# One stage of a decoder step rebuilt: how the state-space mixer of a hybrid layer makes its exponents, places its sample states and shares its products among the engines

## The chip, the cores and the metric

One core of a Trainium2 chip runs the whole kernel. The metric is device microseconds of one execution: the median of three runs before the change is 2999.56 us (2996.31 to 3002.37). The engines are named as the profile names them: PE is TensorE's matmul side and PEld its weight load, DVE is VectorE, ACT is ScalarE, POOL is GpSimd, SP is the queue that issues the DMAs. TensorE's clock has two levels, 1.2 and 2.4 GHz; the profile gives the granted clock of a stretch as a share of the higher one.

## What is computed

The reference is one inference step of a two-layer decoder trunk for a prompt of 1024 rows and 8 samples of 4 rows (32 rows), all in fp32. The layers are a retention and sparse-attention mixer, a pooling and state-space mixer, and a SwiGLU block behind each. The change touches only the second mixer's last stage: the pooling matmuls, and the state-space recurrence ("SSD") of 8 heads of 64 with states of 128, in chunks of 128 rows:

```python
def step(h, inp):                      # one chunk; h: the state that is carried from chunk to chunk
    xc, dtc, ac, bc, cc = inp          # x, step sizes, a = dt * A, and the B and C vectors
    cs = jnp.cumsum(ac, axis=1)
    seg = cs[:, :, None, :] - cs[:, None, :, :]
    lm = jnp.exp(jnp.where(causal[None, :, :, None], seg, -jnp.inf))
    sc = jnp.einsum('bihn,bjhn->bijh', cc, bc) * lm * dtc[:, None, :, :]
    y = jnp.einsum('bijh,bjhp->bihp', sc, xc) + jnp.einsum('bihn,bhpn->bihp', cc, h) * jnp.exp(cs)[..., None]
    w_end = jnp.exp(cs[:, -1:, :] - cs) * dtc
    h_new = h * jnp.exp(cs[:, -1, :])[:, :, None, None] + jnp.einsum('bjhn,bjhp,bjh->bhpn', bc, xc, w_end)
    return h_new, y
```

To y a skip term D * x is added, it is multiplied by a gate (silu of z), and each half of 256 columns is divided by its root mean square and multiplied by a gain. The prompt starts from a zero state. Each of the 8 samples starts from a state that is read from memory, and its new state (512 x 128 numbers) is written out.

## The kernel before, in words

The stages of the program run one after the other, with a barrier of all engines between two of them. The stage in question is `stage_ssd` (L2877). Inside it each engine has its own list of instructions, written out by hand; an engine takes its list strictly in order, and semaphores (`wait_ge`, `then_inc`) hold it where another engine's result or a free buffer is needed. PSUM has 8 banks of 128 x 512 fp32, named `g.ps[:, bank, :]`.

Time is cut into TILES = 9 chunks: 8 of the prompt (128 rows) and a last one with the 32 sample rows. In order, the stage does this:

1. **Sums of a.** PE (L3006 to L3016) makes the running sums of `a` by rows and by chunk, and a second time with heads on the partitions (L3014, 8 matmuls, and L3016). DVE (L3187 to L3204) copies them out and splits the head-wise ones into two fp32r parts, high and low (L3197, L3201). ACT takes the exponentials (L3137 to L3140).
2. **Pooling matmuls** (`mix`, L3029 and L3031): four groups of four matmuls, each group placed by one ACT instruction (L3145).
3. **Sample states in.** 8 loads of 256 KB (L2944); PE turns each by 4 transposes (L3044), DVE copies it to the tile `hs` (L3210), which lies in `g.ht`, printed as `ht_odd`. Two slots and two banks take turns.
4. **The chunk loop** (c = 0 to 8). POOL lays the split sums of chunk c+1 on a diagonal (`diagonal`, L2977, two products of 8 x 1024) and weights x for the state (`ends`, L2986). PE's `sums` (L3060, L3062) adds, per half of four heads, a mask (identity times causal table) and the two spread parts, in fp32r, into two banks that alternate by chunk. ACT makes 8 exponentials of 128 x 128 with a bias per partition (L3155) into `ee`. PE's `pairs` (L3070) makes C·B; DVE multiplies `ee` by it (`weight`, L3227). PE then makes the product with x (L3104, 8 matmuls of 64 columns, "made" below), the carried part C·h (L3087) and the state's update (L3091). DVE weights x by the step size (`steps`, L3217), scales and adds the state (L3238, L3239), scales the carried part (L3247), adds the parts (L3249, L3254), multiplies by the gate (L3255) and sums the squares (L3258). POOL makes the skip term (L3000). The last chunk takes its carried part from the 8 sample states, by 32 matmul instructions (L3098).
5. **Sample states out**, one after the other: DVE masks the weighted x by sample (L3264) and scales the state (L3266), PE makes the update (L3116), DVE adds it (L3268), PE turns the result (L3123), ACT copies it out (L3165), SP stores it (L2950). The prompt's state is turned first (L3110). SP also loads `xt` back, 8 pieces of 528 KB (L2946), after the sample loads.
6. **Root and gain.** One square root on ACT (L3167, with a table load), a reciprocal on DVE (L3272); then per chunk DVE multiplies (L3275), PE turns (L3130, 4 transposes), and ACT places the result with the gain as scale (L3171, 4 instructions of 128 x 128).

Of the kernel before, what the change touches and what calls it, by code (L numbers as in the profile page):

```python
# [63 lines left out]
def rows(t):  # L64

    return P if t < SMP else NS
# [2810 lines left out]
def stage_ssd(g):  # L2877
# [6 lines left out]
    spread_done, decay, weighted, xs, xs_w = (g.sem(f"sd_{n}") for n in ("spread", "decay", "weighted", "xs", "xs_w"))  # L2884
    made, state, chain = g.sem("sd_made"), g.sem("sd_state"), g.sem("sd_chain")
    st_in, st_turned, st_placed = g.slot_sems("sd_st_in", 2), g.sem("sd_st_turned"), g.sem("sd_st_placed")
    s_laid, s_xw, s_up, s_new = (g.sem(f"sd_s_{n}") for n in ("laid", "xw", "up", "new"))
    tables_ready, cum_high, cum_split, negative = (g.sem(f"sd_{n}") for n in
                                                   ("tables", "cum_high", "cum_split", "negative"))
    products, updated, y_read, skipped = (g.sem(f"sd_{n}") for n in ("products", "updated", "y_read", "skipped"))  # L2890
    diag_made, w_ready = g.sem("sd_diag_made"), g.sem("sd_w_ready")
# [3 lines left out]
    with ExitStack() as st:  # L2895
# [9 lines left out]
        turned_off = g.xb[:, 0:BT, :].rearrange("p m n -> p (m n)")  # L2905
        ee = turned_off[:, 0:2 * SH * P].rearrange("p (s h i) -> p s h i", s=2, h=SH)
        csth, cstl = (g.over(f"sd_cst_{part}", "od_xb", 2 * SH * P + n * T, [SH, T], F32R)
                      for n, part in enumerate(("high", "low")))
        dgh = g.room(st, "sd_diag_high", [SH, SH, P], F32R)
        dgl = g.room(st, "sd_diag_low", [SH, SH, P], F32R)  # L2910
        onesr = g.room(st, "sd_ones", [SH, P], F32R)
# [7 lines left out]
        h0 = g.room(st, "sd_h", [P, 512])  # L2919

        hs = g.ht[:, 4:8, :].rearrange("p k n -> p (k n)")[:, 0:NB * 512].rearrange("p (b n) -> p b n", b=NB)
        nat = g.room(st, "sd_nat", [P, 2, 4, SN])
        cz = g.room(st, "sd_cz", [P, 2, NB, NS])
        gains = g.room(st, "sd_gains", [P, 4])
        rs = g.room(st, "sd_rs", [P, TILES * 2])
# [9 lines left out]
        @block.sync  # L2935
        def _(sp):
            sp.dma_start(pw[:, :, :], g.ins["pool_w"][0].rearrange("g c d -> c g d")).then_inc(mix_in, 16)
            with nc.allow_non_contiguous_dma("vectors of 512 across the partitions"):
                sp.dma_start(pool_scale[:, :], g.ins["pool_scale"][0].rearrange("(g p) -> p g", p=P)).then_inc(mix_in, 16)
                sp.dma_start(gains[:, :], g.ins["ssm_norm"][0].rearrange("(k p) -> p k", p=P)).then_inc(small_in, 16)  # L2940
            for b in range(NB):
                if b >= 2:
                    sp.wait_ge(st_turned, b - 1)
                sp.dma_start(nat[:, b % 2, :, :], state_rows[b].rearrange("(c p) n -> p c n", p=P)).then_inc(st_in[b % 2], 16)  # L2944
            for k in range(KD):
                sp.dma_start(g.xt[:, k, :], g.xt_spill[:, k, :]).then_inc(x_in, 16)  # L2946
            for n in range(NB + 1):
                sp.wait_ge(o_copied, n + 1)
                dst = g.outs["ssm_prompt"][0, 0].rearrange("h p n -> (h p) n") if n == 0 else out_rows[n - 1]
                sp.dma_start(dst.rearrange("(c p) n -> p c n", p=P), nat[:, n % 2, :, :]).then_inc(o_stored[n % 2], 16)  # L2950
# [5 lines left out]
        def _(pool):  # L2956
            pool.tensor_tensor(ab[:, :, :], spread(a[0:NS, SMP, :], 0, NB), spread(g.c("seq_of")[0:NS, :], 1, SH),
# [3 lines left out]

            pool.tensor_copy(onesr[:, :], g.c("ones")[0:SH, :])
# [3 lines left out]
            for q in range(2):  # L2966
                pool.tensor_tensor(cz[:, q, :, :], spread(g.xb[:, CT + q, SEQ:T], 0, NB),
                                   g.c("col_seq").rearrange("p (b t) -> p b t", b=NB), ALU.mult).then_inc(s_laid, 1)
            pool.wait_ge(cum_split, 1)
            own = ident[0:SH, 0:SH]  # L2970

            def diagonal(c):
                n = rows(c)
                if c >= 1:
                    pool.wait_ge(spread_done, c)
                for to, part in ((dgh, csth), (dgl, cstl)):
                    last = pool.tensor_tensor(to[:, :, 0:n], spread(part[:, c * P:c * P + n].bitcast(F32), 0, SH),  # L2977
                                              spread(own, 1, n), ALU.mult)
                last.then_inc(diag_made, 1)

            def ends(c):

                n = rows(c)
                if c >= 2:
                    pool.wait_ge(updated, c - 1)
                pool.tensor_tensor(heads(xw[0:n, c % 2, :]), heads(g.xtm[0:n, c, :]), spread(wend[0:n, c, :], 1, SP),  # L2986
# [325 lines left out]
```

## Time and profile before

| what | value |
|---|---|
| median of three runs | 2999.56 us |
| profiled execution: its own time, its span | 2997.13 us, 2995.4 us |
| PE busy, whole span | 2842.6 us (95%) |
| DVE, ACT, POOL busy | 1511.2, 713.4, 357.5 us |
| mean granted TensorE clock | 0.964 |

The span runs from the first to the last instruction; the profiled execution's own time holds 1.73 us more. Of the 40 slices of the page PE is busy in nine tenths or more in nearly all; the exceptions are the start and the slices around the stage in question, where the clock row also drops to 6.

### The profile page before, as it was taken

How to read it: one execution, taken by the hardware profiler on the slowest of the kernel's cores; microseconds unless marked ns; L12 is line 12 of the kernel's file. 1: busy time of each engine (PE TensorE's matmuls, PEld its weight loads, DVE VectorE, ACT ScalarE, POOL GpSimd, SP SyncE). 2: the span in 40 equal slices, each digit the busy share in tenths (PEclk: the TensorE clock that was granted, in tenths of full speed). 3: DMA queues.
4: the chain of work that ended last, by engine and by line, in shares of the span. 5: the costliest groups of instructions: out<-in, count | busy, mean ns of one | idle time of the engine just before them, and what ended most of it. 6: DMA issues, size and time to landing. Idle time of an engine off the chain costs nothing. (4 is left out here: it accounts for less than half of the span.)

```text
span 2995.4 us, 39248 instructions
## 1 busy us (share of the span) xinstructions
PE 2842.6 (95%) x16521; PEld 2613.5 (87%) x16521; DVE 1511.2 (50%) x1989; ACT 713.4 (24%) x1335; POOL 357.5 (12%) x343
## 2 busy tenths in 40 slices
PE   6989999988889999999999999887899999999998
PEld 6967787766389999999999999754899999999998
DVE  4589887874035333333433675375353333334344
ACT  4433232543132111111111322222321111111110
POOL 2357134131300000000000000060000000000000
PEclk8999999999999999999999999966999999999999
DMA  5024354041341112111111211111211121111111
GB/s 179 16 84 123 110 145 140 21 150 33 109 129 36 43 43 62 45 42 42 42 42 57 84 42 47 35 67 32 71 36 43 43 63 43 43 43 43 43 57 59
DMA packets 226321, 193.55 MB, mean 65 GB/s; under 512 B 23067, under 2 KB 185135, under 8 KB 226025
## 3 DMA queue, kind: packets, MB, share of 16 engines
q1 hardware_dynamic: 218577, 168.94, 18.9%
q0 software_dynamic: 7584, 22.30, 2.3%
q8 instruction: 121, 1.98, 0.3%
q14 instruction: 39, 0.32, 0.0%
HBM read 155.33 MB, written 35.73 MB: 64 GB/s over the span
## 5 line engine op out<-in xcount | busy, mean ns | idle before, releaser
L2239 DVE TENSOR_TENSOR xt<-ps,xt 128x1056 f32<-128x1056 f32 x176 | 220.9, 1256 | 185.5 <-PE ps L1973 185.5
L2084 PE MATMUL ps<-ffn_high,f_whG 128*128 128x352 f32 x1056 | 228.6, 324 | 4.9 <-PEq L1801 3.5
L2084 PE MATMUL ps<-ffn_high,f_whU 128*128 128x352 f32 x1056 | 228.4, 324 | 0.0
L2084 PE MATMUL ps<-ffn_high,f_wlU 128*128 128x352 f32 x1056 | 227.6, 323 | 0.0
L2084 PE MATMUL ps<-ffn_high,f_wlG 128*128 128x352 f32 x1056 | 227.5, 323 | 0.0
L2084 PE MATMUL ps<-ffn_low,f_whU 128*128 128x352 f32 x1056 | 227.4, 323 | 0.0
L2084 PE MATMUL ps<-ffn_low,f_whG 128*128 128x352 f32 x1056 | 225.3, 323 | 0.0
L1121 PE MATMUL ps<-pe_wh,even_high 128*128 128x512 f32 (+1 forms) x504 | 204.8, 406 | 12.1 <-POOL pe_wl L822 12.1
L1973 PE MATMUL ps<-f_hidh,f_whD 128*128 128x352 f32 x960 | 207.8, 324 | 0.6 <-DVE xt L2239 0.6
L1973 PE MATMUL ps<-f_hidh,f_wlD 128*128 128x352 f32 x960 | 206.9, 323 | 0.0
L1973 PE MATMUL ps<-f_hidl,f_whD 128*128 128x352 f32 x960 | 206.7, 323 | 0.0
L1122 PE MATMUL ps<-pe_wl,even_high 128*128 128x512 f32 (+1 forms) x504 | 199.9, 397 | 0.0
L1123 PE MATMUL ps<-pe_wh,even_low 128*128 128x512 f32 (+1 forms) x504 | 199.1, 395 | 0.0
L2084 PEld LDWEIGHTS ps<-ffn_high,f_whG 128*128 128x128 f32 x1056 | 179.7, 189 | 6.0 <-issue 6.0
L2084 PEld LDWEIGHTS ps<-ffn_high,f_wlU 128*128 128x128 f32 x1056 | 181.3, 188 | 0.0
L2084 PEld LDWEIGHTS ps<-ffn_high,f_wlG 128*128 128x128 f32 x1056 | 181.2, 188 | 0.0
L2084 PEld LDWEIGHTS ps<-ffn_high,f_whU 128*128 128x128 f32 x1056 | 179.9, 189 | 0.0
L2084 PEld LDWEIGHTS ps<-ffn_low,f_whU 128*128 128x128 f32 x1056 | 179.3, 188 | 0.0
L2084 PEld LDWEIGHTS ps<-ffn_low,f_whG 128*128 128x128 f32 x1056 | 178.9, 188 | 0.0
L678 DVE MAX8 pe_best<-score 128x8 f32<-128x512 f32 (+5 forms) x192 | 171.0, 891 | 5.4
L686 DVE MATCH_REPLACE8 score<-pe_best,score 128x512 f32<-128x512 f32 (+5 forms) x192 | 168.2, 876 | 0.0
L1973 PEld LDWEIGHTS ps<-f_hidh,f_wlD 128*128 128x128 f32 x960 | 164.9, 188 | 0.0
(515 smaller groups left out, 5033.2 us busy)
## 6 DMA issues: line engine op xcount, KB each, us to landing
pe_raw<-in_w_in_even_dram SPq DMA_DIRECT2D x56, 256.0 KB, 3.3
ht_even<-in_w_gate_dram SPq DMA_DIRECT2D x22, 512.0 KB, 5.1
ht_even<-in_w_up_dram SPq DMA_DIRECT2D x22, 512.0 KB, 6.3
ht_even<-in_w_down_dram SPq DMA_DIRECT2D x22, 512.0 KB, 3.9
ht_odd<-in_w_gate_dram SPq DMA_DIRECT2D x22, 512.0 KB, 5.1
ht_odd<-in_w_up_dram SPq DMA_DIRECT2D x22, 512.0 KB, 5.9
ht_odd<-in_w_down_dram SPq DMA_DIRECT2D x22, 512.0 KB, 3.9
xt_spill<-xt SPq DMA_DIRECT2D x16, 528.0 KB, 6.2
```

The lines of the kernel that those rows point to most:

```text
L678: dve.max(top, area).then_inc(found, 1)
L686: dve.match_replace(area, top, area, TAKEN).then_inc(replaced, 1)
L1121: pe.matmul(to, high, wh[:, s % WS, :], start=(k == 0), stop=False)
L1122: pe.matmul(to, high, wl[:, s % WS, :], start=False, stop=False)
L1123: last = pe.matmul(to, low, wh[:, s % WS, :], start=False, stop=(k == KD - 1))
L1973: last = pe.matmul(g.ps[0:out_rows, b0 + c, 0:THIRD], lhs, rhs[:, c * THIRD:(c + 1) * THIRD], start=(first and n == 0), stop=(final and n ...
L2084: last = pe.matmul(g.ps[:, (0 if kind == "G" else 3) + c, 0:THIRD], lhs[kind][:, k * P:(k + 1) * P], rhs[:, k, c * THIRD:(c + 1) * THIRD], ...
L2239: dve.tensor_tensor(xv, g.ps[:, 3 * (m % 2):3 * (m % 2) + 3, 0:THIRD], xv, ALU.add).then_inc(added, 1)
```

## The change

It rewrites the lists of all five engines in `stage_ssd`; what is computed stays.

- **Exponents.** The head-wise sums (L3014, L3016), their split (L3197, L3201) and the diagonals on POOL (L2977) go. ACT scales the triangle of ones ("upper") by `a`, one 128 x 128 instruction per head and chunk (`ramps`), and PE adds them up with a matrix of ones, an fp32 matmul of 512 columns per half, on top of the same mask matmul. The two banks no longer alternate by chunk: half 0 is bank 0, half 1 bank 1.
- **Sample states.** Turning a state in, its scaling, update, turning out, copy and store move from steps 3 and 5 into iteration c of the chunk loop (sample c in, sample c-1 out). The scaling reads the turned state straight from PSUM (`st_scaled`); ACT places the copy that the last chunk needs (`st_placed`). The mask by sample is put on B once (`bz`) instead of on x 8 times.
- **Products.** POOL takes `steps`, the sum of the carried part and the skip term ("joined") and the gate; ACT takes the squares, with an accumulated sum. DVE keeps the operations that read PSUM, and the state's scaling.
- **Order.** PE makes `sums(0)` ahead of the pooling matmuls, and `pairs(c+1)` after made(c). SP loads `xt` back right after the first two sample loads.
- **End.** The gain becomes a row on all partitions and goes into DVE's instruction (two per chunk); ACT copies 128 x 512 at once.

The core of the diff (removed bodies stand above in the kernel before):

```diff
         def _(sp):
+            load(0)
+            load(1)
+            sp.dma_start(gains[:, :], g.ins["ssm_norm"][0].partition_broadcast(P)).then_inc(small_in, 16)
             for k in range(KD):
                 sp.dma_start(g.xt[:, k, :], g.xt_spill[:, k, :]).then_inc(x_in, 16)
+            for c in range(NB):
+                if c >= 1:
+                    store(c - 1)
+                if c + 2 < NB:
+                    sp.wait_ge(st_turned, c + 1)
+                    load(c + 2)
+            store(NB - 1)
+            store(NB)
...
         def _(pool):
...
             for c in range(TILES):
                 n = rows(c)
+                if c + 1 < SMP:
+                    scale_ends(c + 1)
                 if c + 1 < TILES:
-                    diagonal(c + 1)
-                    ends(c + 1)
+                    scale_steps(c + 1)
+                if c >= 1:
+                    pool.wait_ge(carried, c)
+                    pool.wait_ge(skipped, c + 1)
+                    pool.tensor_tensor(g.xtm[0:n, c, :], g.xtm[0:n, c, :], t1[0:n, :], ALU.add).then_inc(joined, 1)
+                if c + 1 < TILES:
+                    skip(c + 1)
...
+                pool.wait_ge(y_sum, c + 1)
+                pool.tensor_tensor(g.xtm[:, c, :], g.xtm[:, c, :], g.z[:, c, :], ALU.mult).then_inc(gated, 1)
...
         def _(pe):
+            def sums(c):
+                n = rows(c)
+                for half in range(2):
+                    pe.wait_ge(ramped, 2 * c + half + 1)
+                    if c >= 1:
+                        pe.wait_ge(decay, 2 * c + half - 1)
+                    to = g.ps[0:n, half, 0:4 * n]
+                    pe.matmul(to, causalr[:, :] if c < SMP else newr[:, :], spread(identr[0:n, 0:n], 0, 4),
+                              start=True, stop=False)
+                    pe.matmul(to, g.c("ones")[0:n, 0:n], ramp[0:n, half, :, 0:n], start=False, stop=True
+                              ).then_inc(spread_done, 1)
...
+            pe.wait_ge(tables_ready, 1)
             sums(0)
+            for m in range(4):
+                mix(m)
+            pe.wait_ge(mix_placed, 3)
             pairs(0)
             for c in range(TILES):
...
                 if c + 1 < TILES:
                     sums(c + 1)
                 if c >= 1:
+                    turn_out(c - 1)
                 if c < SMP:
+                    turn_in(c)
                     if c >= 1:
+                        pe.wait_ge(state, c)
...
                     last.then_inc(updated, 1)
+                    update_sample(c)
...
                 pe.wait_ge(weighted, c + 1)
+                pe.wait_ge(xs, c + 1)
+                if c >= 1:
+                    pe.wait_ge(y_sum, c)
                 for h in range(SH):
                     last = pe.matmul(g.ps[0:n, 3, h * SP:(h + 1) * SP], ee[0:n, c % 2, h, 0:n],
                                      xd[0:n, c % 2, h * SP:(h + 1) * SP], start=True, stop=True)
                 last.then_inc(made, 1)
+                if c + 1 < TILES:
+                    pairs(c + 1)
...
         def _(act):
+            ramps(0)
...
+            decays(0)
...
+            ramps(1)
             for c in range(TILES):
+                if c >= 1:
+                    copy_out(c - 1)
+                if c + 1 < TILES:
+                    decays(c + 1)
+                if c < SMP:
+                    act.wait_ge(st_scaled, c + 1)
+                    act.copy(hs[:, c, :], g.ps[:, 6, :]).then_inc(st_placed, 1)
+                if c + 2 < TILES:
+                    ramps(c + 2)
+                if c >= 1:
+                    squares(c - 1)
+            copy_out(NB)
+            squares(TILES - 1)
...
         def _(dve):
...
             for c in range(TILES):
+                if c >= 1:
+                    dve.tensor_tensor(heads(t1[0:n, :]), heads(g.ps[0:n, 4, :]), spread(ex[0:n, c, :], 1, SP), ALU.mult
+                                      ).then_inc(carried, 1)
                 if c < SMP:
+                    dve.tensor_tensor(heads(hn[:, c % 2, :]), heads(g.ps[:, 6, :]), spread(eend_s[:, c, :], 1, SP), ALU.mult
+                                      ).then_inc(st_scaled, 1)
                     dve.wait_ge(updated, c + 1)
...
                 dve.wait_ge(made, c + 1)
+                dve.tensor_tensor(g.xtm[0:n, c, :], g.ps[0:n, 3, :], g.xtm[0:n, c, :], ALU.add).then_inc(y_sum, 1)
+                if c < SMP:
+                    dve.tensor_tensor(hn[:, c % 2, :], g.ps[:, 7, :], hn[:, c % 2, :], ALU.add).then_inc(s_new, 1)
                 if c + 1 < TILES:
                     weight(c + 1)
```

The new lists hold these waits: `turn_out(c-1)` waits for s_new(c-1) and turns into bank 7; `turn_in(c)` waits for load c and for st_placed(c-1), and turns into bank 6; `update_sample(c)` waits until state c-1 is copied out of bank 7 (the first one for `bz`, s_split), and has two matmuls there. `ramps(c)` waits, per half, for `sums(c-1)`; `decays(c)`, per half, for `sums(c)`. `squares` waits for the gate and has two Squares of 128 x 256 with an accumulated sum. On DVE the carried part waits for crossed(c), at which PE has made C·h, and for joined(c-1), `st_scaled` for the state turned in, y_sum for made(c) and joined(c), s_new for the sample's update. On POOL `scale_steps(c+1)` waits for made(c-1), `scale_ends(c+1)` for updated(c-1). Behind the loop DVE waits for all squares, and has two instructions per chunk with `scalar=rs`, `in1=gains`.

## Rows read from the trace of the kernel before

**Rows 1.** The stage cut in eight stretches: busy time per engine, clock, DMA

```profile
core 0: us, PE busy (x) PEld busy (x) DVE busy (x) ACT busy (x) POOL busy (x), PEclk, DMA share, GB/s
1921.20:1929.40 8.20, 4.42 (x28) 2.88 (x28) 3.56 (x12) 1.28 (x1) 2.67 (x10) 0.61 0.39 96
1929.40:1939.30 9.90, 9.88 (x34) 6.72 (x35) 1.94 (x2) 4.13 (x7) 4.69 (x3) 0.81 0.01 2
1939.30:1953.70 14.40, 7.28 (x32) 4.60 (x30) 5.52 (x9) 1.14 (x1) 0.00 (x0) 0.64 0.55 172
1953.70:1971.50 17.80, 15.01 (x41) 9.98 (x41) 3.37 (x6) 4.34 (x16) 11.93 (x8) 0.50 0.49 192
1971.50:2038.30 66.80, 57.42 (x238) 43.73 (x237) 61.82 (x84) 14.49 (x56) 39.44 (x25) 0.72 0.00 1
2038.30:2048.20 9.90, 8.07 (x49) 4.42 (x50) 3.85 (x9) 0.00 (x0) 0.00 (x0) 1.00 0.01 2
2048.20:2083.00 34.80, 24.36 (x64) 14.55 (x64) 16.91 (x33) 4.68 (x8) 0.00 (x0) 0.56 0.21 60
2083.00:2098.80 15.80, 10.04 (x40) 7.07 (x40) 5.93 (x12) 11.49 (x39) 0.00 (x0) 0.50 0.06 17
```

**Rows 2.** Waits of the stage: who waited for whom, us in total, times, longest

```profile
DVE ht_odd L3268 <- PE ps L3116: 17.6, 8, 2.3
```

**Rows 3.** Single lines on DVE: duration ns lowest/median/highest

```profile
L3255 DVE TENSOR_TENSOR od_xtm<-od_xtm,od_z x9: 691/693/2269, 1974.1 to 2050.4; 128x512 f32<-128x512 f32 x9
...
L3239 DVE TENSOR_TENSOR sd_h<-ps,sd_h x7: 691/692/694, 1981.2 to 2037.2; 128x512 f32<-128x512 f32 x7
...
L3227 DVE TENSOR_TENSOR od_xb<-od_xb,ps x9: 407/1220/1222, 1959.9 to 2038.3; 128x1024 f32<-128x1024 f32 x8, 32x256 f32<-32x256 f32 x1
```

**Rows 4.** PE in order of time: start us, us; runs of equal instructions merged

```profile
1939.09 0.63 PE L3044 MATMUL ps<-cst,sd_nat 128*128 128x128 f32 x4
...
1944.02 1.11 PE L3044 MATMUL ps<-cst,sd_nat 128*128 128x128 f32 x4 [1.00 <-DMA sd_nat<-in_state_ssm_dram]
...
1967.93 3.52 PE L3104 MATMUL ps<-sd_xd,od_xb 128*128 128x64 f32 x16
...
1973.06 0.80 PE L3060 MATMUL ps<-sd_ident,sd_causal 128*128 128x512 f32 x1
...
1974.93 2.08 PE L3087 MATMUL ps<-sd_h,od_xb 128*128 128x256 f32 x4
...
1998.80 1.90 PE L3104 MATMUL ps<-sd_xd,od_xb 128*128 128x64 f32 x16
2000.50 0.47 PE L3060 MATMUL ps<-sd_ident,sd_causal 128*128 128x512 f32 x1
...
2003.95 1.14 PE L3087 MATMUL ps<-sd_h,od_xb 128*128 128x256 f32 x4 [1.24 <-DVE sd_t L3249]
...
2089.91 2.12 PE L3130 MATMUL ps<-cst,od_xtm 128*128 128x128 f32 x8 [0.47 <-DVE od_xtm L3275]
```

**Rows 5.** Group of another stage: fp32 matmuls of 512 columns: busy us, mean ns

```profile
L1544 PE MATMUL ps<-kt,qt 128*128 128x512 f32 x48 | 24.6, 594 | 0.0
```

**Rows 6.** Groups on ACT, shapes apart, the last two from the first stage

```profile
L3155 ACT ACTIVATE od_xb<-ps,sd_ncs 128x128 f32<-128x128 f32 x64 | 17.4, 382 | 66.8 <-PE ps L3062 66.8
...
L3165 ACT COPY sd_nat<-ps 128x512 f32<-128x512 f32 x9 | 5.3, 585 | 47.7 <-PE ps L3123 30.8 <-PE ps L3110 16.9
...
L3167 ACT ACT_TABLE_LOAD x1 | 1.3, 1283 | 0.0
...
L365 ACT ACTIVATE n_waste<-x_rows 128x1024 f32<-128x1024 f32 x8 | 8.6, 1071 | 0.0
...
L365 ACT ACTIVATION_READ_ACCUMULATOR n_waste<-x_rows 128x1 f32 x8 | 1.6, 204 | 0.0
```

**Rows 7.** Single lines on POOL: duration ns lowest/median/highest

```profile
L2986 POOL TENSOR_TENSOR sd_xw<-od_xtm,sd_wend x9: 1032/1480/1541, 1933.1 to 2026.8; 128x512 f32<-128x512 f32 x8, 32x512 f32<-32x512 f32 x1
...
L2977 POOL TENSOR_TENSOR sd_diag_high<-sd_cst_high,cst x9: 604/1886/1887, 1929.3 to 2022.5; 8x1024 fp32r<-8x1024 f32 x8, 8x256 fp32r<-8x256 f32 x1
```

More of the change, by code:

```diff
@@ L3135, in _, with ramps, decays, copy_out @@
         def _(act):
+            def ramps(c):
+                n = rows(c)
+                steps = g.c("upper") if c < SMP else g.c("upper_s")[0:NS, :]
+                for half in range(2):
+                    if c >= 1:
+                        act.wait_ge(spread_done, 2 * c + half - 1)
+                    for h in range(4):
+                        col = 4 * half + h
+                        last = act.activation(ramp[0:n, half, h, 0:n], steps, ACT.Copy, scale=a[0:n, c, col:col + 1])
+                    last.then_inc(ramped, 1)
+            def decays(c):
+                n = rows(c)
+                if c >= 2:
+                    act.wait_ge(made, c - 1)
+                for half in range(2):
+                    act.wait_ge(spread_done, 2 * c + half + 1)
+                    for h in range(4):
+                        col = 4 * half + h
+                        last = act.activation(ee[0:n, c % 2, col, 0:n], g.ps[0:n, half, h * n:(h + 1) * n], ACT.Exp,
+                                              bias=ncs[0:n, c, col:col + 1])
+                    last.then_inc(decay, 1)
+            def copy_out(n):
+                act.wait_ge(o_turned, n + 1)
+                if n >= 2:
+                    act.wait_ge(o_stored[n % 2], 16 * (n // 2))
+                act.copy(nat_out[:, n % 2, :], g.ps[:, 7 if n < NB else 6, :]).then_inc(o_copied, 1)
+            def squares(c):
+                act.wait_ge(gated, c + 1)
+                for q in range(2):
+                    part = slice(q * 256, (q + 1) * 256)
+                    last = act.activation(g.z[:, c, part], g.xtm[:, c, part], ACT.Square,
+                                          accum_out=rs[:, 2 * c + q:2 * c + q + 1])
+                last.then_inc(squared, 1)
+            ramps(0)
             act.wait_ge(cum_ready, 1)
@@ L3169, in _ @@
                 act.wait_ge(y_turned, t + 1)
-                for m in range(4):
-                    last = act.activation(g.ht[:, 4 + m, t * P:t * P + rows(t)], g.ps[:, 2 + t % 2, m * P:m * P + rows(t)],
-                                          ACT.Copy, scale=gains[:, m:m + 1])
-                last.then_inc(y_placed, 1)
+                act.copy(g.ht[:, 4:8, t * P:t * P + rows(t)],
+                         g.ps[:, 2 + t % 2, :].rearrange("p (k i) -> p k i", k=4)[:, :, 0:rows(t)]).then_inc(y_placed, 1)
         @block.vector
```

331 lines of the change are left out of this document (136 added, 195 removed).

## The prediction, made before the change was run

> **What bounds the kernel now.** I read the windows of the stage first, then its waits, then single lines. The change lies in one stage of 177.6 us, the sum of the eight stretches [rows 1]; outside it nothing is edited, so the rest counts as unchanged. In the stage no engine is the bound throughout. The first four stretches (8.2 + 9.9 + 14.4 + 17.8 = 50.3 us) reach to the end of the first "made": in the third PE is busy 7.28 of 14.40 us and POOL and ACT hardly, since loads, transposes and copies of the sample states take turns. In the fifth, the seven chunks to 2038.3, DVE is busy 61.82 of 66.80 us: DVE is the bound there, 9.5 us a chunk, while the clock is 0.72. In the seventh (34.8 us) eight sample states pass through DVE, PE and ACT one by one: the longest wait, DVE for the update's matmul, is paid 8 times, 17.6 us [rows 2]. The last stretch (15.8 us) is root and gain, at 0.50.
>
> Why DVE takes 9.5 us a chunk is seen in its lines: an operation with two SBUF inputs has a median of 0.69 us but goes up to 2.27, while those with one input in PSUM stay within 0.69 and 1.22 whatever POOL does [rows 3]. So the long ones come from POOL's work beside them, not from size.
>
> **The change, part by part.** I forecast which engine sets an iteration of the new loop, then add head, last chunk and tail.
>
> *PE, one iteration, high level.* Made 1.7 us (next start 2000.50 minus 1998.80); carried part and state update 1.14 each, and the sample's update of the same 256 columns 1.14 too; turning a state in and one out 0.63 each; pairs, half the columns, 0.57 (an estimate from 1.14); the sums of two halves, each the mask at 0.47 [rows 4] and an fp32 matmul of 512 columns in two instructions of 24.6 / 48 = 0.51 [rows 5], together 2 x 1.49 = 2.98. Sum 9.9 us. These runs overlap by some tenths where they touch, so 9.0 is the low end.
>
> *PE, low level.* Made 3.52, three times 2.08, two times 1.11, pairs 1.04, sums 2 x (0.80 + 2 x 1.02) = 5.68, where 1.02 is twice the 0.51 [rows 4, 5]: 18.7 us.
>
> *DVE.* Five operations of 512 columns that read PSUM, one state scaling in SBUF, one weight: 6 x 0.69 + 1.22 = 5.4; the one with two SBUF inputs may lose up to 2.27 - 0.69 = 1.6 [rows 3]. At most 7.0.
>
> *POOL.* Diagonals go (2 x 1.89); five products and sums of 512 columns come to 5.2 at 1.03 each, 7.7 at 1.54 [rows 7].
>
> *ACT.* Eight exponentials 8 x 0.272 = 2.17 (17.4 / 64); eight ramps are not shown. They have a scale per partition in place of a bias and read SBUF; I bound them by 0.27 and, from 1.071 us for 1024 columns [rows 6], by nothing above 0.4, and take 0.27, the row of the same shape: 2.17. Two copies at 0.585; two squares of 256 columns, 0.39 each between those two rows, each with a 0.204 read of the accumulator. Sum 6.7 us.
>
> So PE is the longest, and DVE's 9.5 gives way to PE's 9.9. One closed ring is near it: C·h of chunk c frees DVE to scale (0.69), then to scale the state (0.69), ACT places it (0.585) and only then makes the ramps (2.17), PE their second half (1.5), two turns (1.26) and the next C·h (1.14): 8.0, with a tenth (an estimate) for each of eight hand-overs 8.9. It stays under 9.9, so a delay of a us on ACT or DVE would show.
>
> *The level.* In the old loop PE was held up by DVE each chunk (1.24 us at 2003.95, [rows 4]) and its clock fell and rose, 0.72 on average [rows 1]. In the new one I find no such wait at the high level: sums and pairs cover y_sum, s_new and weight (0.69 + 0.69 + 1.22 = 2.6 against 3.5). I take 10.4 us, the 9.9 and half a us for what is left of waits and low stretches: 7 x 10.4 = 72.8 against 66.8, a **loss of 6.0**.
>
> A rule speaks against it. The row first: while PE does nothing but transposes, 2.12 us for eight, the clock stays at 0.50 to the end, with PE busy 10.04 of 15.80 us [rows 1, 4]; two sets of transposes now come into each iteration. The Trainium skill, TensorE: Matmul & The Clock Gate, Part 4, says that transposes do not count as a busy array in the way that matmuls do. By the row the 1.26 us of them, between longer matmuls, cost what they take; by the rule an iteration could drop to the low price, which is a rival below.
>
> *Head.* The head-wise sums and their split go. ACT makes the first half of ramps(0) in 4 x 0.27 = 1.1 us; sums(0) ends, at the low level, 5.7 later, near 1928. The pooling matmuls had 9.9 us at 0.81 [rows 1]; they now come with PE already at work, and I take 9.0: 1937. ACT places the last group (1.1, as for 1024 columns) and makes ramps(1), first half 1.1: 1939.2. PE then has sums(1) 2.98, a turn 0.63, two updates 2.28 and made 1.7: 1946.8, so the head is 25.6 us against 50.3, **24.7 gained**. The new product `bz` (32 x 2048) isn't shown: by 8 x 1024 at 1.89 it takes 3.8, by 512 columns at 1.03 it takes 4.1 [rows 7]; from the last pooling matmul that ends at 1941.1, before its matmul at 1943.9. If POOL were held by 3 us more it would cost 0.2.
>
> *Moved DMAs.* SP now issues the eight loads of `xt` behind sample loads 0 and 1. In the old order they fell together with the first chunk, at 192 GB/s and a share of 0.49 [rows 1], and held nobody. Load 2 queues behind them, but is needed two iterations later. On SP, store c-1 stands ahead of load c+2; it waits for ACT's copy in iteration c, and the load has more than an iteration left. On POOL the gate's wait for y_sum holds the next scale_ends, scale_steps and joined; the first that DVE needs is joined, some 6 us later. I cost these at nothing; without that cover a late load would show as PE waiting for a DMA.
>
> *Last chunk.* y_sum and s_new of chunk 7, with hand-overs 1.6; turn 0.63; PE's 8.07 for the sample states' C·h and made, at 1.00 [rows 1]; turning the prompt's state 0.63: 10.9 against 9.9, **1.0 lost**.
>
> *Tail.* The two stretches of 34.8 + 15.8 = 50.6 become: carried part, joined and y_sum end 1.0 behind made; gate 1.1; squares 1.2; a table load of 1.28 [rows 6]; scaling, root and reciprocal of 18 columns 0.7 together, and the first gain 0.8 (both estimates below the 0.69 of 512 columns each, with hand-overs); nine tiles at PE's 2.12 / 2 = 1.06 [rows 4], 9.5; a copy 0.6. Sum 16.2; **34.4 gained**. At the high level nine tiles go with DVE, 0.75 each, 2.8 less.
>
> *Sum.* 24.7 - 6.0 - 1.0 + 34.4 = 52.1 us; the profiled execution's 2997.13 becomes 2945.0. The median of the runs, 2999.56, lies 2.4 above that execution; I add it: **2947 us**.
>
> **The rivals.**
>
> *The clock stays as unsteady as in the old loop.* At 0.72 on average PE is at the low level for 56% of the time; with 9.9 and 18.7 that gives 1 / (0.44 / 9.9 + 0.56 / 18.7) = 13.5 us an iteration, 21.7 more in seven: 2969. For it: the ring of 8.9 leaves little slack, transposes come in, and made and the mask kept their form. Against it: the idle time in which the clock fell was DVE's, which is gone. Chance 0.15.
>
> *The clock stays low from head to last chunk.* Each iteration then costs 18.7, the pooling 15 instead of 9, the last chunk 17: 31.6 + 130.9 + 17 + 16.2 = 195.7 against 177.6, 18 more than before: 3018, slower. It decides from (177.6 - 31.6 - 17 - 16.2) / 7 = 16.1 us an iteration on. For it: 17.8 us at 0.50 with PE busy 15.01 [rows 1]. Against it: 0.81 and 1.00 in the stretches with fp32 matmuls of 256 and more columns, of which an iteration now has more than half its time. Chance 0.05.
>
> *Squares beside exponentials need table loads.* No row shows Square next to Exp; the only ones run by themselves [rows 6]. Two loads of 1.28 an iteration bring ACT to 9.3 and the ring to at most 9.9: 0 to 1.0 an iteration, 2947 to 2954. The Trainium skill, ScalarE: Activation LUTs, section on what a table load costs, gives about 2.66 us for each switch, drain included; by that ACT would have 12.0 an iteration, and the sum would be some 11 us higher, 2958. Chance 0.06.
>
> **How the numbers follow.** Forecast 0.70, its own range 2935 to 2956 (9.0 to 11.5 an iteration, tail at either level); unsteady clock 0.15; tables 0.06; low clock 0.05; 0.04 for a head and a loop still shorter than 2934. The range that holds 8 in 10 takes in the forecast, the tables and the unsteady clock at its price: 2934 to 2969. A measurement of this kernel tells about 0.2%, 6 us, from no change. Faster by more: 0.94; within: 0.01; slower by more: 0.05, the low clock.
>
> **What would show it.** Right: made(0) ends within 27 us of the stage's start; iterations of 9 to 11.5 us with PE busy in nearly all of them, clock above 0.85; DVE busy under 7 us in each, no line with a PSUM input above its 0.69 or 1.22; no loop of sample states behind the last chunk; some 16 us from the last made to the next stage. Wrong: PE waiting for ACT's ramps or copies in each iteration (the ring), table loads inside the loop, a clock near 0.7, or transposes that wait for a load.

## The result, and the profile after

The changed kernel takes **2926.0 us** (median of 4, 2925.6 to 2927.6) against 2998.4 of the kernel before (2996.3 to 3002.4): ratio 0.9758, 95% interval 0.9741 to 0.9775, 2.4% faster. The forecast was 2947, its range began at 2934: the sign was right, but the time lies below the range, with a gain of 72 us where 52 were summed. The profiled execution took 2926.16 us (span 2924.3, clock 0.982).

The windows of the stage, cut after the ends of "made" as the steps of the prediction were (columns as in [rows 1]):

```profile
core 0: us, PE busy (x) PEld busy (x) DVE busy (x) ACT busy (x) POOL busy (x), PEclk, DMA share, GB/s
1920.90:1928.30 7.40, 7.31 (x22) 4.70 (x23) 1.17 (x8) 6.72 (x21) 4.51 (x10) 0.64 0.72 183
1928.30:1943.80 15.50, 13.63 (x67) 9.56 (x65) 2.61 (x3) 12.10 (x29) 7.75 (x6) 1.00 0.71 277
1943.80:2000.80 57.00, 57.00 (x326) 43.56 (x326) 39.84 (x50) 40.78 (x146) 41.67 (x35) 1.00 0.20 56
2000.80:2014.20 13.40, 12.26 (x60) 6.36 (x59) 2.27 (x4) 1.97 (x6) 1.94 (x2) 0.75 0.07 20
2014.20:2028.40 14.20, 6.86 (x39) 5.22 (x36) 8.34 (x21) 7.16 (x15) 1.84 (x2) 0.76 0.06 19
```

The stage takes 107.4 us (to 2028.3) instead of 177.6; what follows it takes 896.0 instead of 896.6, and it begins at 1920.9 instead of 1921.2, so the gain lies in the stage. Head 22.9 (forecast 25.6), seven chunks 57.0 (72.8), last chunk 13.4 (10.9), tail 14.2 (16.2). In the loop PE is busy for 57.00 of 57.00 us at a granted clock of 1.00, no other engine for more than 42: the bound has gone from DVE to PE, as forecast, but at another price. The last of the seven iterations, whose sums are of the 32 sample rows, takes 7.25, the others 8.27. PE in order of time, as in [rows 4], one iteration and then the last chunk:

```profile
1950.18 2.00 PE L3152 MATMUL ps<-sd_xd,od_xb 128*128 128x64 f32 x16
1952.02 0.66 PE L3074 MATMUL ps<-od_xb 128*128 128x128 f32 x4
1952.43 0.48 PE L3050 MATMUL ps<-sd_ident,sd_causal 128*128 128x512 f32 x1
1952.75 1.02 PE L3052 MATMUL ps<-od_xb,cst 128*128 128x512 f32 x2
1953.20 0.80 PE L3050 MATMUL ps<-sd_ident,sd_causal 128*128 128x512 f32 x1
1953.84 1.02 PE L3052 MATMUL ps<-od_xb,cst 128*128 128x512 f32 x2
1954.70 0.60 PE L3102 MATMUL ps<-cst,od_xb 128*128 128x128 f32 x4
1955.13 0.60 PE L3085 MATMUL ps<-cst,sd_nat 128*128 128x128 f32 x4
1955.57 1.03 PE L3125 MATMUL ps<-sd_h,od_xb 128*128 128x256 f32 x4
1956.43 1.03 PE L3130 MATMUL ps<-sd_xw,od_btm 128*128 128x256 f32 x4
1957.39 1.12 PE L3095 MATMUL ps<-sd_xws,od_up 32*128 32x256 f32 x4
1958.45 2.00 PE L3152 MATMUL ps<-sd_xd,od_xb 128*128 128x64 f32 x16
...
2002.14 1.11 PE L3102 MATMUL ps<-cst,od_xb 128*128 128x128 f32 x4 [1.14 <-DVE od_xb L3305]
2003.18 9.55 PE L3140 MATMUL ps<-ht_odd,sd_cz 128*32 128x256 f32 x32
```

From one made to the next are 8.27 us, though the durations in between add up to 10.4: by the rows each run is still ending when the next has begun (1.03 long, but the next starts 0.86 later). The profile models the ends of matmuls, so a run's price in a stream is the distance between starts. In the last chunk PE stands 1.14 us for s_new, and then the turn and the first part of the sample product run at the low level (0.50 from 2002.1 to 2008.0). DVE's groups in the loop (busy us, mean ns | idle before, and for whom):

```profile
L3292 DVE TENSOR_TENSOR sd_h<-sd_h,sd_eend 128x512 f32<-128x512 f32 x7 | 9.6, 1378 | 0.0
L3282 DVE TENSOR_TENSOR sd_t<-ps,sd_exp 128x512 f32<-128x512 f32 x7 | 4.8, 691 | 13.0 <-PE ps L3125 13.0
```

DVE now waits for PE, 1.9 us a chunk. As in [rows 3], operations that read PSUM keep 0.69, and the one with two SBUF inputs is stretched. ACT in the tail, in order of time:

```profile
2016.93 0.42 ACT L3204 ACTIVATE od_z<-od_xtm 128x256 f32<-128x256 f32 x1 [3.00 <-POOL od_xtm L3028]
...
2017.86 1.28 ACT L3238 ACT_TABLE_LOAD   x1
```

The load is Sqrt's; there is none between the exponentials and squares of the loop.

### The profile page after: what moved, and what is told of

Its sections match the earlier page's. It is cut to its first block and busy times, and to the rows that moved or that the text cites. A ratio compares the mean times of both kernels' runs of the same rounds, so it can differ in the third digit from the quotient of the medians.

```text
span 2924.3 us, 39257 instructions
## 1 busy us (share of the span) xinstructions
PE 2802.4 (96%) x16503; PEld 2587.7 (88%) x16503; DVE 1461.9 (50%) x1914; ACT 740.6 (25%) x1424; POOL 356.9 (12%) x351
## 5 line engine op out<-in xcount | busy, mean ns | idle before, releaser
L2084 PE MATMUL ps<-ffn_high,f_whG 128*128 128x352 f32 x1056 | 228.6, 324 | 5.5 <-PEq L1801 3.5
L2084 PE MATMUL ps<-ffn_high,f_whU 128*128 128x352 f32 x1056 | 228.4, 324 | 0.0
L2084 PE MATMUL ps<-ffn_high,f_wlU 128*128 128x352 f32 x1056 | 227.6, 323 | 0.0
L2084 PE MATMUL ps<-ffn_high,f_wlG 128*128 128x352 f32 x1056 | 227.5, 323 | 0.0
L2084 PE MATMUL ps<-ffn_low,f_whU 128*128 128x352 f32 x1056 | 227.4, 323 | 0.0
L2084 PE MATMUL ps<-ffn_low,f_whG 128*128 128x352 f32 x1056 | 225.3, 323 | 0.0
L2084 PEld LDWEIGHTS ps<-ffn_high,f_whG 128*128 128x128 f32 x1056 | 179.7, 189 | 6.6 <-issue 6.6
L2084 PEld LDWEIGHTS ps<-ffn_high,f_wlU 128*128 128x128 f32 x1056 | 181.4, 188 | 0.0
L2084 PEld LDWEIGHTS ps<-ffn_high,f_wlG 128*128 128x128 f32 x1056 | 181.2, 188 | 0.0
L2084 PEld LDWEIGHTS ps<-ffn_high,f_whU 128*128 128x128 f32 x1056 | 179.9, 189 | 0.0
L2084 PEld LDWEIGHTS ps<-ffn_low,f_whU 128*128 128x128 f32 x1056 | 179.3, 188 | 0.0
L2084 PEld LDWEIGHTS ps<-ffn_low,f_whG 128*128 128x128 f32 x1056 | 178.9, 188 | 0.0
```

Source lines behind the costliest of these rows:

```text
L2084: last = pe.matmul(g.ps[:, (0 if kind == "G" else 3) + c, 0:THIRD], lhs[kind][:, k * P:(k + 1) * P], rhs[:, k, c * THIRD:(c + 1) * THIRD], ...
```

## The experiments

"Stage" is the time from the stage's first matmul to the first of the output projection (L1834); what the stages around it gain or lose, a us or two, is not in it. Before it is 184.8, after the change 114.5. "Iteration" is made to made.

| kernel | median, us | ratio to before, 95% | stage | iteration |
|---|---|---|---|---|
| carried part twice (DVE) | 2929.0 | 0.9766 (0.9738 to 0.9795) | 115.2 | 8.27 |
| turn ahead of sums (PE waits) | 2934.8 | 0.9786 (0.9750 to 0.9821) | 118.4 | 9.37 |
| 128-row update twice | 2935.8 | 0.9785 (0.9767 to 0.9803) | 120.6 | 9.13 |
| sums in fp32r | 2920.9 | 0.9738 (0.9722 to 0.9755) | 106.0 | 7.19 |
| exponents as before | 2963.8 | 0.9877 (0.9857 to 0.9897) | 151.0 | 11.2 to 13.7 |
| products on DVE | 2924.0 | 0.9744 (0.9725 to 0.9764) | 113.7 | 8.27 |
| states turned in the head | 2935.1 | 0.9786 (0.9758 to 0.9815) | 123.3 | 7.83 |
| sample update after the loop | 2928.2 | 0.9760 (0.9742 to 0.9777) | 118.6 | 6.58 |
| squares after the loop | 2928.5 | 0.9764 (0.9736 to 0.9793) | 118.1 | 8.27 |
| no sample update | 2917.3 | 0.9727 (0.9699 to 0.9756) | 97.0 | 6.58 |
| 32-row update twice | 2941.3 | 0.9807 (0.9779 to 0.9836) | 128.3 | 9.1 to 10.8 |
| the same, apart | 2936.8 | 0.9792 (0.9764 to 0.9820) | 122.6 | 9.52 |
| 8-row matmuls added | 2947.8 | 0.9825 (0.9796 to 0.9853) | 133.1 | 9.98 |
| sample product first | 2922.0 | 0.9736 (0.9720 to 0.9752) | 109.0 | 8.27 |
| four edits | 2917.7 | 0.9726 (0.9713 to 0.9739) | 107.0 | 8.27 |

### What bounds the loop

**Carried part twice.** `+ link(dve.tensor_tensor(... t1 ...))` ahead of the same operation.

> VectorE makes the carried part twice in each iteration, 0.69 us and a hand-over more, right at the start of the ring. Theory A: 0 to 0.3 us an iteration, 2926 to 2928. Theory B: the whole 0.7 to 0.8, seven or eight times, 2931 to 2932.

Not an iteration changed, and PE never waited in the loop: DVE and the ring have slack. The 0.7 us of stage stand behind the loop, where PE waits 7.02 us for DVE instead of 6.32. The total lies between the two theories' numbers.

**Turn ahead of sums.** `turn_out(c - 1)` goes ahead of `sums(c + 1)`.

> The turning out of state c-1 stands ahead of sums(c+1) on TensorE, so that TensorE waits for y_sum and s_new in each iteration: 0.2 + 0.69 + 0.69 + 0.1 less the 0.42 of pairs, 1.2 us. Theory A with a clock that holds: 8.27 + 1.2 = 9.5 us an iteration, 8 to 9 us in all, 2935, clock 1.00 in the loop. Theory C, the clock holds only because TensorE is never held up: it falls to about 0.7 to 0.8, iterations of 11 to 13.5 us, 2946 to 2963.

PE waits in every iteration, and each is longer by just that, 1.10 with the hand-over; the clock stays at 1.00 there, theory A. This short wait cost itself and nothing more:

```profile
1961.95 0.66 PE L3074 MATMUL ps<-od_xb 128*128 128x128 f32 x4
1963.49 0.66 PE L3102 MATMUL ps<-cst,od_xb 128*128 128x128 f32 x4 [0.88 <-DVE od_xb L3305]
...
2009.30 0.66 PE L3102 MATMUL ps<-cst,od_xb 128*128 128x128 f32 x4 [1.14 <-DVE od_xb L3305]
2009.89 7.09 PE L3140 MATMUL ps<-ht_odd,sd_cz 128*32 128x256 f32 x32
```

The last two rows are the last chunk, whose order this edit leaves alone. PE stands the same 1.14 us there as in the changed kernel, but turn and product then run at the high level, 7.09 us where the changed kernel took 9.55. That is most of why the stage grew by only 3.9 us when the iterations grew by 7.7 together.

**128-row update twice.** `+ for again in range(2):` around the chunk update's two matmuls.

> The chunk update's two matmuls (128 rows, 256 columns, fp32r) are issued twice, the second over the first: the same columns, type and place in the order as in the run that doubled the sample update, but 128 rows where that had 32. That one's clock fell in four of seven iterations. Theory R (rows count: it fell after a stretch of matmuls on 32 rows): the granted clock of the loop stays 1.00, every iteration is 8.27 + 0.87 to 0.95 = 9.1 to 9.2, 2932 to 2934. Theory W (any more work in the loop brings the clock down): iterations of 10.8 among those of 9.1, 2938 to 2943.

Every full iteration 9.13, +0.86: the distance between starts, not the 1.14 by which the prediction priced such a run. The clock held, theory R, though the total is 2 us above its numbers. (The matmuls are fp32, two instructions each, not fp32r.) The doubled run, with the distance to the next row, 1.82 = 0.86 + 0.96:

```profile
1949.42 1.89 PE L3131 MATMUL ps<-sd_xw,od_btm 128*128 128x256 f32 x8
1951.24 1.13 PE L3095 MATMUL ps<-sd_xws,od_up 32*128 32x256 f32 x4
```

**Sums in fp32r.** `ramp` and the ones become F32R tiles (the sums are rounded).

> The triangles and the ones of the sums in fp32r instead of fp32 (the exponents are rounded, so it computes a little less exactly); nothing else. Theory A (TensorE alone bounds the loop): the sums, 2.26 start to start for two sets of 512 columns in fp32, go at the speed of the update's fp32r matmuls, about 0.44 to 0.6 for the two: 8.27 - 1.7 = 6.6 an iteration if nothing else is near; VectorE (5.7), ScalarE (5.8) and GpSimd (6.0 busy) have 0.6 left, so 6.6 to 7.3: 7 to 12 less, 2914 to 2919, provided the clock holds. Theory B (other engines and the ring of waits bind at nearly the same time): 7.8 or more an iteration, 2923 to 2926.

7.19, 1.08 less: at the high end of theory A's iterations. The total is no guide here, since its four runs lie between 2915.2 and 2925.0. The starts are even and PE waits for 0.5 us in the whole loop, so it is still the bound; the saving of 1.7 was expected too high. The sums go from 2.27 to 1.13 from start to start: the two masks stay in them, which the expectation forgot (and the update's matmuls, by which it priced them, are fp32).

### The parts of the change, undone one by one

**Exponents as before.** Head-wise sums, `csth`/`cstl` and `diagonal(c)` return; on POOL `diagonal(c + 2)` stands behind join(c).

> The exponents' part of the change alone is undone: sums head by head, split high and low on VectorE in the head, diagonals on GpSimd, and two more matmuls a half on TensorE; the new loop and the products on GpSimd stay. Theory A (in the new loop TensorE bounds at 8.27, and the moves between engines only keep the others below that): GpSimd, busy 41.67 of 57.00 us (6.0 an iteration), takes two diagonals of 1.88 each [rows 7], 9.7 an iteration, and becomes the bound; TensorE's sums rise by the two extra sets with their eight rows of weights, 8.27 + 0 to 2.2. So 9.7 to 10.5 an iteration, 7 x 1.4 to 2.2 = 10 to 16 more, and 3 to 8 more in the head: 2939 to 2950. Theory B (the scaled triangles themselves bring the gain): most of the 70 us comes back, above 2970.

+36.5 us of stage; the total lies between the two theories' numbers. Measured from the stage's start, made(0) comes 10.6 later, and in the loop PE waits for POOL in six of the chunks and then works partly at the low level (clock 0.78 from 1952 to 2028). The extra matmuls alone cost nothing: at the high level, in the head, the sums with diagonals took 2.15 from start to start, the new ones take 2.27 in the loop. The waits of PE in the loop (us in total, times, longest):

```profile
PE ps L3078 <- POOL sd_diag_low L3019: 9.7, 6, 2.0
```

```profile
1978.55 0.66 PE L3103 MATMUL ps<-od_xb 128*128 128x128 f32 x4
1981.15 0.50 PE L3078 MATMUL ps<-sd_ident,sd_causal 128*128 128x512 f32 x1 [1.94 <-POOL sd_diag_low L3019]
1981.58 0.79 PE L3080 MATMUL ps<-sd_diag_high,sd_ones 8*128 8x512 f32 x1
```

(PE in order of time, from the same kernel.) This looks like the first rival of the prediction, an iteration at an unsteady clock, 13.5 forecast there and 12.7 on average here, though with a wait for POOL that the rival did not have. With the scaled triangles the loop stayed out of it; how much of this cost belongs to where I put the diagonals in POOL's order was not separated.

**Products on DVE.** Step sizes, join and gate move from `pool.` to `dve.`.

> The three products that the change put on GpSimd (x by the step sizes, the join of the outputs, the gate) go back to VectorE; all else as in the changed kernel. Theory A (TensorE alone bounds the loop at 8.27 us an iteration, the ring has slack): VectorE, busy 39.84 of the loop's 57.00 us (5.7 an iteration), takes three more SBUF products; by [rows 3] they took 0.69 each there before, by the changed kernel's SBUF-only operation at L3292 1.38: 7.8 to 9.8 an iteration. At the low end the loop stays at 8.27 and the time within 2 us of 2926; at the high end 9.8 an iteration, 7 x 1.5 = 11 more, 2937. Theory B (the move to GpSimd is where the 70 us come from): at least a third of it comes back, 2950 or more.

Iterations unchanged, stage 0.8 shorter: theory A. DVE has room for them (50.10 busy of 58.00 us), and with POOL busy for 15 us of these instead of some 42, the state's scaling with two SBUF inputs (L3292 above, L3296 in this kernel) takes 0.86, not 1.38. Moving these products to GpSimd brought nothing here.

**States turned in the head.** `for b in range(NB): turn_in(b)` ahead of `pairs(0)`, with loads and placing.

> The turning in and the placing of the eight sample states go back ahead of the chunk loop, in two banks by turns, with their loads, as the kernel before had them; scaling, update and turn out stay in the loop. Theory A (that part gains by filling TensorE's time in the loop instead of a chain of loads, turns and copies in the head): the loop loses 0.43 an iteration, 8.27 to 7.8, 3 less in seven; the head gets 8 times 0.6 to 1.8 (a turn alone, up to the 14.4 us that the third stretch of [rows 1] took for them), 5 to 14 more: 2928 to 2937. Theory B (the loads were the cause, and they are early enough now): the head gets under 5 more and the total is 2923 to 2928.

A: the loop loses 0.44 an iteration, the head gets 13.6 us longer, and PE waits for the loads there:

```profile
1942.93 1.69 PE L3085 MATMUL ps<-cst,sd_nat 128*128 128x128 f32 x8 [2.52 <-DMA sd_nat<-in_state_ssm_dram]
1946.46 1.11 PE L3085 MATMUL ps<-cst,sd_nat 128*128 128x128 f32 x4 [1.84 <-DMA sd_nat<-in_state_ssm_dram]
```

**Sample update after the loop.** `update_sample`, `turn_out`, copy and store in a loop of their own behind the last chunk.

> The sample states' part of the change alone is undone: scaling, update, turn out and store of the eight go back behind the chunk loop, in two banks by turns, as the kernel before had them (turn in and placing stay in the loop); all else as in the changed kernel. Theory A (the part gains by taking a chain of eight out of the tail into a loop that pays for it in TensorE time): iterations 6.6 us as in the run without the sample update, 7 x 1.7 = 12 less, and the last chunk 2 to 4 less; the tail gets eight times a chain of 2.1 (VectorE's two operations) to 4.5 (update, sum, turn, copy, store one after the other), 17 to 36 more: 2928 to 2949. Theory B (the tail's gain was due to the normalization that GpSimd and ScalarE took into the loop, not to the samples): 2914 to 2926.

Until the last full chunk 11.8 us are saved, in the last chunk 4.9, in the head 1.1; the tail is 21.9 longer: +4.1 of stage, theory A at its low end. What the part gains in the tail it mostly pays in the loop. The samples' chain behind the loop has PE busy for 21.44 of 22.00 us, at a clock of 0.52.

**Squares after the loop.** `squares(c - 1)` leaves ACT's loop.

> The squares and their sums on ScalarE leave the loop and come all after the last copy of states, in the tail; nothing else. Theory A (moving them into the loop cost nothing there, since ScalarE is no bound, and shortened the tail by their own time): the loop stays at 8.27, the tail gets 8 x 0.81 = 6.5 more, 2931 to 2934. Theory B (the tail is set by another chain, normalization on VectorE): 2925 to 2928.

+3.6, between the two: nearly half of the squares fit in where ACT had waited 3.0 us for the last gate.

**No sample update.** Left out: scaling, update, turn, copy and store of the sample states (their output is not written).

> Leaves out, for the eight samples, the scaling of the state, its update, the turning out, the copy and the store; a state is still turned in and placed. It prices the sample states inside the loop. Theory A: each iteration loses TensorE's 0.43 + 1.06 = 1.5 us, to 6.8, 12 us in all, 2914; VectorE's 1.37 and ScalarE's 0.59 count for nothing. Theory B: the ring keeps most of its length (it loses only the 0.69 of the scaling), 5 us, 2921.

6.58: 1.69 less, theory A in the loop. By distances between starts that is 1.06 + 0.43 = 1.49 for the matmuls left out, and 0.2 where matmuls no longer change from 128 rows to 32 and back: the chunk update now takes 0.86 instead of 0.96, made 1.73 instead of 1.84:

```profile
1946.91 1.03 PE L3124 MATMUL ps<-sd_xw,od_btm 128*128 128x256 f32 x4
1947.77 1.89 PE L3145 MATMUL ps<-sd_xd,od_xb 128*128 128x64 f32 x16
1949.50 0.66 PE L3070 MATMUL ps<-od_xb 128*128 128x128 f32 x4
```

Only 9 of the 17.5 us of stage reach the total. Part of the rest is seen in a later stage: from 2300 to 2900 PE stands 6.8 us at L2084 where it stood 1.9 in the changed kernel. The profile names no releaser, so the cause stays open.

Undone one by one, the parts give back 36.5 + 8.8 + 4.1 + 3.6 - 0.8 = 52 of the stage's 70 us. The other 18 are what the parts do together, the new order of the head and the rewritten end; they were not taken apart.

### When the clock falls

**32-row update twice.** `+ for again in range(2):` around the sample update's matmuls.

> The two matmuls of a sample's update are made twice in each iteration (the second pair writes the same numbers again). Theory A, TensorE's array is the bound of the loop and every other engine has slack: each of the eight iterations grows by the 0.95 to 1.06 us of that pair, from 8.27 to about 9.3, 7.5 to 8.5 us in all, 2934 us. Theory B, the ring C·h - carried - state scaling - placing - ramps - sums sets the 8.27 and TensorE only looks full: less than 0.3 an iteration, 2926 to 2928.

Where the clock held, +0.87: PE is the bound, but the second pair costs less than A's 0.95 to 1.06. In four of the seven iterations made, pairs and part of the sums ran at the low level, and the total is above both theories' numbers:

```profile
1959.69 1.99 PE L3096 MATMUL ps<-sd_xws,od_up 32*128 32x256 f32 x8
1961.61 2.72 PE L3153 MATMUL ps<-sd_xd,od_xb 128*128 128x64 f32 x16
1964.13 1.17 PE L3074 MATMUL ps<-od_xb 128*128 128x128 f32 x4
```

PE never waited there, and the doubled 128-row update above did not do this. So I asked whether the 32 rows do it by their number or by standing next to made.

**The same, apart.** The second pair stands ahead of the chunk update, in its bank.

> The sample update's two matmuls (32 rows, 256 columns) are issued twice as in the run that doubled it, but the second pair stands ahead of the chunk update, into that bank (and is overwritten by it), not beside the first pair. Theory P (the clock fell there because matmuls on 32 rows and the made ones of 64 columns stood in one stretch): the clock holds at 1.00, iterations of 8.27 + 0.87 to 0.95 = 9.1 to 9.2, 2932 to 2935. Theory N (their number in an iteration decides): some iterations of 10.8 again, 2938 to 2943.

The clock of the loop holds at 1.00: theory P. The pair costs more than I said, 1.25, with two more changes between 32 and 128 rows, so the total lies above P's numbers. The edit also splits the stretch of 32-row matmuls in two; whether its length counted or the made ones next to it was not separated.

**8-row matmuls added.** Ahead of each half: `+ for extra in range(2): pe.matmul(to, identr[0:SH, 0:n], spread(identr[0:SH, 0:n], 0, 4), ...)`.

> The changed kernel with two more matmuls ahead of each half of the sums (8 rows, 512 columns, fp32r; overwritten by the half's first matmul), as wide as those of the run that put the diagonals back, which took 12.7 us an iteration at a mean granted clock of 0.78; no wait is added. Theory R (matmuls on few rows bring the clock down by themselves): the clock falls in several iterations as when the 32-row update was doubled, 10.5 to 13 an iteration, 2942 to 2960. Theory V (that run lost by its ring: GpSimd's join, then its diagonals, then the sums, with TensorE standing): the clock holds at 1.00 and the four add their own time, 4 x 0.23 to 0.39, so 9.2 to 9.8 an iteration, 2932 to 2937.

The clock of the loop holds at 1.00, every full iteration 9.98, so in the loop V is right in kind and low in price: 0.43 for each of the four. But the total lies within R's numbers, because the head is 9.2 us longer. Its first nine us have a clock of 0.50 (0.71 in the changed kernel), and behind PE's wait of 1.87 us for the ramps it fell once more, where the changed kernel with the same wait held 1.00:

```profile
1941.13 0.73 PE L3051 MATMUL ps<-sd_ident 8*128 8x512 f32 x2 [1.87 <-ACT od_xb L3180]
...
1943.30 1.22 PE L3051 MATMUL ps<-sd_ident 8*128 8x512 f32 x2
```

So in the loop these matmuls on few rows left the clock alone; in the head, behind a wait, they may not have. The doubled 32-row pair next to made brought it down without a wait.

### The last chunk, and a faster version

**Sample product first.** In the last chunk `turn_out(7)` goes behind the sample product.

> Only the last chunk's order on TensorE changes: the product of the sample rows with their states goes ahead of the last turn of the chunk states, so that nothing stands still for the new states. Theory A (TensorE stood 1.14 us for the states, then its clock fell, and the last chunk took 13.4 where 10.9 were forecast): the product takes 7.07 instead of 9.55 and the stage 1.1 + 2.5 = 3 to 5 less: 2921 to 2923. Theory C (the clock falls there in any order, since the matmuls before are of few rows): no change beyond 1 us, 2925 to 2927.

Theory A's time: nothing stands still ahead of the product, it runs at the high level, and from the last made of 128 rows to that of 32 it takes 10.1 instead of 14.5.

```profile
2001.16 7.07 PE L3140 MATMUL ps<-ht_odd,sd_cz 128*32 128x256 f32 x32
2008.16 0.66 PE L3102 MATMUL ps<-cst,od_xb 128*128 128x128 f32 x4
```

That the wait brings the clock down is shown only in part. In all four runs without it here (this one, the four edits, and the two with no sample update in the loop) the product took 7.07. In twelve profiles with a wait of 1.14 or 1.24 us at this place it took 8.0 to 9.6 in eleven, but 7.09 in the one with the turn ahead of the sums. The kernel before stood even longer ahead of it, and it ran at 1.00:

```profile
2040.12 7.07 PE L3098 MATMUL ps<-ht_odd,sd_cz 128*32 128x256 f32 x32 [1.87 <-issue]
```

**Four edits.** That one; the three products on DVE; `ramps(1)` behind the first placement of the mix; and `+ act.activation(early, ..., ACT.Sqrt)` ahead of the last squares.

> Four edits to the changed kernel, none of which leaves work out: the three products back on VectorE (they cost nothing in the loop there, and the head was 1.1 shorter); the sample product ahead of the last turn in the last chunk (3.9 less when done alone); the second chunk's triangles right after the first mix placement on ScalarE (TensorE waited 1.9 to 2.1 us for them in the head); the Sqrt table asked for before the last squares (its load of 1.28 stood in the tail's chain at L3238). If TensorE alone bounds the loop and the head and tail are chains of waits, the four add up: 3.9 + 1.1 + 1.9 + 1.3 = 8 less than 2926: 2918, from 2915 to 2921. If they hide behind one another or shift waits to later stages: 2921 to 2925.

2917.7, as summed, and its interval lies below that of the changed kernel; of the versions that compute all in full it has the lowest median, though its interval touches that of the product first alone. That the sum came out is partly luck. In the profile the head gained 1.2 of 3.0, since PE now waits 0.76 for ACT ahead of the fourth pooling group; the last chunk gained 4.4, and the tail 1.9 where 1.3 were expected. The early load works: no other load stands between it, the squares and the root:

```profile
2005.86 1.28 ACT L3231 ACT_TABLE_LOAD   x1
2007.16 0.20 ACT L3231 ACTIVATE sd_early<-sd_eend 128x1 f32<-128x1 f32 x1
2007.27 0.40 ACT L3197 ACTIVATE od_z<-od_xtm 128x256 f32<-128x256 f32 x1
```

## Why the prediction was right, and where it failed

**The step that failed** is "I take 10.4 us" for an iteration: 15.8 of the 18 us of stage that were missed. It had two parts. The 9.9 added up durations of merged runs: three updates at 1.14, where the starts are 0.86, 0.96 and 1.06 apart; two turns at 0.63 (0.43 and 0.44), pairs 0.57 (0.41), sums 2.98 (2.27); only made was priced by starts, in [rows 4], at 1.7 against 1.84. That makes 8.27, and the seventh iteration, short at 7.25, was priced like the rest. The text saw that runs "overlap by some tenths" and put the low end at 9.0, still too high, because each of the runs that touch gives some 0.16 us back (2.00 against 1.84, 1.03 against 0.86), and the sums' more. The doubled chunk update, +0.86, shows it. The Trainium skill, TensorE: Matmul & The Clock Gate, sections Single matmul latency and Back-to-back issue gap, keeps the two prices apart, with 166 ns that a single bf16 matmul has on top of its columns at the high level; the trace's 0.16 agrees, but as a modelled end and not as a measurement of its own. The other part was half a us for waits and low stretches; PE had neither.

**Right:** DVE's bound gives way to PE. The ring (the doubled carried part shows it) and the moved DMAs cost nothing, and no matmul waited for a load. DVE is busy 5.8 us an iteration (at most 7.0 forecast), POOL 6.0 (5.2 to 7.7), ACT 5.9 (6.7).

**Head**, 2.7 better: the first sums, priced at the low level, took 3.9 instead of 5.7 because the clock rose in them, the pooling 7.7 instead of 9.0, and the matmuls behind the wait for ACT's ramps (1.87 us) some 0.9 less, by starts; a later start of the sums and a longer wait took 1.3 of that back. **Last chunk**, 2.5 worse: "y_sum and s_new of chunk 7" was priced, but the turn and product behind it at the high level; part of them ran at the low one, and why remains open. **Tail**, 2.0 better: the nine turns went partly at the high level, which the prediction had given as the other case.

**Rivals.** Table loads for squares beside exponentials: none in the loop; refuted. (Its ring of at most 9.9 does not follow from its rows: 8.9 with one load of 1.28 makes 10.2.) The clock low throughout, and slower: refuted, at 1.00. Unsteady as in the old loop: not in this kernel, but two of the runs show that it lies near, with PE held up by POOL's diagonals or with one more pair of 32-row matmuls. The Trainium skill, TensorE: Matmul & The Clock Gate, Part 4, says that transposes do not count as a busy array in the way that matmuls do. With two sets in each iteration the clock stayed at 1.00, so between longer matmuls they did no harm. The tail goes against the rule: from 2020.6 on PE does nothing but transposes, and its clock rose from 0.50 to 1.00 within them. Eight take 1.11 us at its end, where the kernel before took 2.12 to the end [rows 4]. Up to 2025.0, just before it rose, PE had been busy for 4.36 of 4.40 us (rows in order of time, then windows with the columns of [rows 1]):

```profile
2020.64 5.22 PE L3163 MATMUL ps<-cst,od_xtm 128*128 128x128 f32 x24 [6.32 <-DVE od_xtm L3317]
2026.19 1.11 PE L3163 MATMUL ps<-cst,od_xtm 128*128 128x128 f32 x8 [0.33 <-DVE od_xtm L3317]
```

```profile
2022.00:2023.00 1.00, 1.00 (x6) 0.71 (x5) 1.00 (x4) 0.73 (x2) 0.00 (x0) 0.50 0.00 0
2026.00:2027.20 1.20, 1.01 (x8) 0.84 (x8) 0.92 (x3) 0.88 (x3) 0.00 (x0) 1.00 0.00 0
```

## What to carry to other kernels

Price a run of matmuls in a stream by the distance from its start to the next start, and take a duration only for the last one of a chain. When a loop becomes bound by TensorE, moving work among the other engines neither gains nor loses as long as TensorE does not come to wait for it, as it did for the diagonals on POOL; what gains is work that leaves TensorE, or a chain of waits that comes into the loop from the head or tail, less what it then costs there. Where the next wait on TensorE can be filled by a long product that is ready, put that product first: the wait goes, and here the low clock that mostly came behind it went too.

## What had not been expected of the hardware

A change of rows between neighbouring matmuls costs: two fp32 matmuls of 256 columns took 0.86 from start to start between others of 128 rows, 0.96 ahead of 32 rows, and those on 32 rows 1.06 ahead of 128. Matmuls of 8 rows and 512 columns in fp32r added 0.43 each, where the masks with 128 rows took 0.24 to 0.31 in the fp32r run. The same 32-row matmuls brought the clock down in one place of an iteration and left it at 1.00 in another. Why it falls behind the stretch of 32-row and made matmuls, and not behind a wait of 0.88 us in every iteration, stays open; so does why a wait of 1.14 us ahead of the same product was followed by the low level in most kernels and by the high one in another. In the tail TensorE's clock rose from 0.50 to 1.00 in a stretch of transposes alone.
